# Key and value groups of a transformer layer in another order: K K V K K V, V stored group by group

## The chip, the cores and the metric

The program runs on all 8 cores of one Trainium2 chip. Every core computes the same amount of work on its own 1024 token positions, and the cores do not exchange data. The metric is device time in microseconds (us) of the slowest core, smaller is better. TensorE (PE in the profile) does the matrix products, VectorE (DVE) and ScalarE (ACT) copy, add and apply functions, GpSimd (POOL) and SyncE (SP) issue the transfers between device memory (HBM) and the on-chip memory (SBUF). POOL issues those that turn float32 into bfloat16 on the way.

## The reference

One layer of a decoder with three gated branches: block-sparse causal attention, a chunked gating unit (SGU) and a cross attention into 256 memory tokens. Cut to what matters here:

```python
proj = x @ w_in                         # x: (2, 4096, 2048)
q_a, k_a, v_a, z_a, u_g, v_g, z_g, q_c, z_c, g_logit = split(proj)
y_a = moba_attention(q_a, k_a, v_a) * silu(z_a)   # 8 heads of 128, blocks of 256 keys, best 3 past blocks + own
y_g = gelu(u_g) * (w_s_causal @ layer_norm(gelu(v_g)) + b_s) * silu(z_g)
mem_k, mem_v = mem @ w_mem_k, mem @ w_mem_v
y_c = softmax(q_c @ mem_k.T * scale) @ mem_v * silu(z_c)
merged = g0 * (y_a @ w_branch_attn) + g1 * (y_g @ w_branch_sgu) + g2 * (y_c @ w_branch_mem)
out = layer_norm(alpha * x + merged @ w_out)
```

A core needs the keys and values of all 4096 positions of its sequence, so beside its own 1024 it computes K and V for the other 3072.

## The kernel before

Each engine has a program written out by hand, and semaphores tie them together. An engine works through its program strictly in the written order, and so a wait holds up all that stands behind it on that engine. This holds for SP and POOL too, which issue the DMAs in the order of their programs.

The stages: the values of the gating unit, K and V of the core's own positions (up to about 183 us of the profile), then K and V of the other positions (the **groups**, 183 to 583 us), then eight attention heads, memory attention, the branch merge and the output.

**The groups.** The 3072 other positions come in 6 blocks of 512 (`xc`, two buffers, loaded by `load_xc`). A block has 6 groups: four of K (two heads each, 256 columns per matmul) and two of V (four heads each, 512 columns per matmul), numbered n = 0 to 35 over all blocks in the list `GROUPS`. A group is one 2x2 block product done with seven products instead of eight (`kv_product`, m = 0 to 6), and each product is 8 matmuls. So a K group has 56 matmuls of 256 columns, and a V group has 56 of 512. The seven products need sums of blocks of x (`sum_xc`, five per block of positions, on DVE) and of the weights (`sum_wk(0..3)` once per pair of heads, `sum_wv`), and the results are put together by ACT and DVE in the rows of lines 1010 to 1040 and 1338 to 1377. ACT copies two products aside ("s1", "s2") before PE may run product m = 3, and DVE makes the sum "w" before m = 4. A V group uses the whole width of the temporaries, so a group next to a V group waits until the last sum of its neighbour is done (`same_temps`).

In block 0 the order is V V K K K K, in the others K K K K V V.

**The stores.** A K group is put together in `kst[i % 2]` (two buffers) and SP stores it to `kT_scr` (256 pieces of 1 KB). Before ACT writes a K group into its buffer it waits for the store two K groups back (`st_k`, line 1031 is the copy behind that wait). The V groups of a block fill `vst` together, and SP stores it once per block to `v_scr`: 1056 KB in 1024 pieces of 1056 bytes, one for each head and partition.

**Memory tokens.** Eight times, in front of the groups in `MEMORY_AT` (7, 10, 13, ...), PE projects one slice of the memory tokens (`memory_kv`, 16 + 16 matmuls of 256 columns) with weights `mk` and `mv`. POOL streams them into slots 2 and 3 of the ring `ws`, one load of 512 KB each, as soon as the slice before has been used.

**POOL's list.** For every n, POOL's program has, in this order: at n = 5, 11, 17, 23 the wait for the end of group n and `load_xc` (2 MB as bfloat16); for n in `MEMORY_AT` the next `mk` and `mv`; for odd n the wait for the end of group n and one of 16 copies of `wo` into `wo_scr` (512 KB each).

**After the groups.** `xT`, the core's own x, has been stored to `xo_scr`, because its room holds the weight sums `wks` and the memory tokens `memT`. SP loads it back in four parts of 1 MB (semaphores `l_xr`) and PE waits for all four before it projects q, zg, u and z of head 0 (L648). The normalized SGU values are loaded back from `vn_scr` (2 MB) into the buffer of `xc[0]`. The weights u and z of head 0 go into slots 0 and 1, which lie in the room of `vst`, so POOL waits for the last V store (`st_v`), and the weights q and zg of head 1 wait until PE is done with u and z of head 0.

## Time and profile before

| | |
|---|---|
| time, median of 3 runs | 1665.36 us (1664.47 to 1669.9) |
| profiled execution | 1667.11 us, span 1665.6 us on core 2, the slowest |
| spans of cores 0 to 7 | 1661.5, 1645.8, 1665.6, 1649.3, 1646.6, 1660.6, 1643.5, 1658.9 us |
| PE busy | 1571.8 us, 94% of the span |
| DVE, ACT, POOL busy | 56%, 29%, 7% of the span |
| mean granted clock of TensorE on core 2 | 0.973 of full speed |

Times in a trace count from the start of the span. A row of waits tells which line of which engine stood still and what released it. A row of a timeline has the start, the length, the line and the operation, and in brackets the idle time ahead of it. A row of DMA issues has the size and the time from issue to landing. The span and what lies around it (1.5 us) make up the time of the execution.

### The profile page before, as it was taken

To read this page: it belongs to the slowest core of one execution; us is meant where nothing else is said; L and a number is where in the kernel's file an instruction comes from. 1 tells how busy PE (TensorE), PEld (TensorE's weight loads), DVE (VectorE), ACT (ScalarE), POOL (GpSimd) and SP (SyncE) were. 2 spreads that over 40 slices of the span, in tenths; PEclk is the share of its full clock that TensorE was granted. 3 is DMA by queue.
4 is the path that set the end of the run, shared out by engine and by line. 5 is a ranking of instruction groups with operands and counts; after the bars stand their busy time and mean duration, and the time that the engine had idled before them with its cause. 6 is when DMAs were issued, how large, how long until landed. Compare 5 with 4: busy or idle time off the path is not lost.

```text
span 1665.6 us, 26169 instructions; the slowest of 8 cores (1643.5 to 1665.6 us)
## 1 busy us (share of the span) xinstructions
PE 1571.8 (94%) x9128; PEld 837.3 (50%) x9128; DVE 928.5 (56%) x1695; ACT 482.9 (29%) x870; POOL 118.1 (7%) x227
## 2 busy tenths in 40 slices
PE   8999998977969879999999999999999999999997
PEld 3444475635556535666555554444444444444443
DVE  2875663433535325555555535576555665565488
ACT  2210122211222126767666632221212112111000
POOL 3100000000000000000000010011111111110000
PEclk8999999979889999999999999999999999999999
DMA  9997957648274676556666454334444454446722
GB/s 142 176 169 186 171 115 126 98 93 140 56 142 91 195 183 162 128 145 154 161 159 151 108 91 74 51 63 90 83 83 76 84 93 82 85 77 204 289 102 101
DMA packets 74831, 207.28 MB, mean 124 GB/s; under 512 B 9808, under 2 KB 35152, under 8 KB 68176
## 3 DMA queue, kind: packets, MB, share of 16 engines
q0 software_dynamic: 32112, 110.18, 40.7%
q1 hardware_dynamic: 42592, 95.43, 17.3%
q8 instruction: 77, 1.26, 0.3%
q14 instruction: 50, 0.41, 0.1%
HBM read 283.77 MB, written 40.37 MB: 195 GB/s over the span
## 4 chain that ended last, share of the span: by engine, by line
PE 75%; DMA 16%; DVE 4%; issue 2%; ACT 1%; POOL 1%; SPq 0%; DVEq 0%; ACTq 0%; POOLq 0%
PE ps L648 19%; PE ps L887 17%; PE ps L926 10%; PE ps L725 8%; DMA kT_scr<-R_P 7%; PE ps L935 6%; PE ps L728 5%; PE ps L783 4%; PE ps L761 4%; DMA R_MG<-wBvg 3%; DMA xo_scr<-R_XT 3%; DMA R_P<-tril 2%; DMA R_P<-wA 1%; PE ps L686 1%; DVE R_P L1195 1%
## 5 line engine op out<-in xcount | busy, mean ns | idle before, releaser
L648 PE MATMUL ps<-R_XT,R_P 128*128 128x512 bf16 x1536 | 387.7, 380 | 11.1 <-DMA R_P<-wA 10.9
L648 PEld LDWEIGHTS ps<-R_XT,R_P 128*128 128x128 bf16 x1536 | 147.3, 98 | 151.9 <-issue 13.8
L1063 ACT ACTIVATE R_P<-ps 128x512 bf16<-128x512 f32 (+2 forms) x320 | 169.0, 557 | 37.2 <-PE ps L761 28.6
L887 PE MATMUL ps<-R_XT,R_P 128*128 128x512 bf16 x768 | 169.8, 379 | 0.1
L926 PE MATMUL ps<-R_Y,R_P 128*128 128x512 bf16 x736 | 162.6, 379 | 0.0
L1441 DVE TENSOR_TENSOR R_P<-R_P 128x512 bf16<-128x512 bf16 (+2 forms) x336 | 114.0, 371 | 38.3 <-ACT R_P L1063 31.9
L887 PE MATMUL ps<-R_P 128*128 128x512 bf16 x576 | 128.6, 379 | 0.4 <-ACT R_MG L987 0.4
L887 PEld LDWEIGHTS ps<-R_XT,R_P 128*128 128x128 bf16 x768 | 75.1, 98 | 90.9 <-issue 0.6
L783 PEld LDWEIGHTS ps<-R_MG,R_P 128*128 128x128 bf16 x1152 | 89.0, 98 | 56.7 <-issue 1.3
L926 PEld LDWEIGHTS ps<-R_Y,R_P 128*128 128x128 bf16 x736 | 72.0, 98 | 86.9
L761 PE MATMUL ps<-R_P,R_MG 128*128 128x512 bf16 (+3 forms) x432 | 115.2, 309 | 0.0
L783 PE MATMUL ps<-R_MG,R_P 128*128 128x129 bf16 x1152 | 114.5, 220 | 0.0
L728 PE MATMUL ps<-R_P,R_Y 128*128 128x256 bf16 x576 | 72.2, 282 | 22.6 <-ACT otmp L1017 21.1
L887 PEld LDWEIGHTS ps<-R_P 128*128 128x128 bf16 x576 | 56.2, 98 | 68.6 <-issue 1.1
L728 PEld LDWEIGHTS ps<-R_P,R_Y 128*128 128x128 bf16 x576 | 57.5, 101 | 32.5 <-issue 24.1
L1338 DVE TENSOR_TENSOR otmp<-ps,otmp 128x256 f32<-128x256 f32 (+1 forms) x36 | 18.5, 513 | 91.2 <-PE ps L725 55.1
L725 PE MATMUL ps<-R_MG,R_P 128*128 128x512 bf16 x288 | 64.3, 379 | 0.0
L1350 DVE TENSOR_TENSOR R_P<-ps,otmp 128x256 f32<-128x256 f32 (+1 forms) x36 | 18.4, 512 | 77.4 <-ACT R_P L1031 70.7
L987 ACT ACT_TABLE_LOAD x28 | 35.9, 1283 | 85.0 <-PE ps L648 84.9
L1100 ACT COPY R_P<-ps 128x512 f32<-128x512 f32 x24 | 14.1, 586 | 159.3 <-PE ps L887 159.3
L1168 DVE TENSOR_TENSOR R_P<-ps,R_P 128x512 f32<-128x512 f32 x64 | 40.3, 685 | 34.3 <-PE ps L606 32.0
L728 PE MATMUL ps<-R_P,R_XT 128*128 128x256 bf16 x384 | 51.7, 289 | 8.0 <-DVE R_P L1315 8.0
(191 smaller groups left out, 2041.4 us busy)
## 6 DMA issues: line engine op xcount, KB each, us to landing
R_P<-wA POOLq DMA_DIRECT2D x96, 512.0 KB, 7.0
R_P<-wbr POOLq DMA_DIRECT2D x46, 256.0 KB, 5.6
v_scr<-R_P SPq DMA_DIRECT2D x8, 1056.0 KB, 25.3
R_MG<-v_scr SPq DMA_DIRECT2D x8, 1056.0 KB, 15.9
kT_scr<-R_P SPq DMA_DIRECT2D x32, 256.0 KB, 8.8
wo_scr<-wo POOLq DMA_DIRECT2D x16, 512.0 KB, 8.4
R_MG<-kT_scr SPq DMA_DIRECT2D x8, 1024.0 KB, 11.0
R_Y<-xc POOLq DMA_DIRECT2D x3, 2048.0 KB, 19.2
```

Source lines behind the costliest of these rows:

```text
L648: i = h.matmul(PS[bank_of[name]][:, :], lhsT=ws[sl][:, kc, :], rhs=xT[:, kc, half * 512:(half + 1) * 512], start=kc == 0, stop=kc == 15)
L725: i = h.matmul(PS[bank][:, :], lhsT=side[:, kc, 128 * g:128 * g + 128], rhs=rhs, start=first, stop=last, skip_group_check=m in (3, 4, 5))
L728: i = h.matmul(PS[bank][:, 0:256], lhsT=lhsT, rhs=side[:, kc, :], start=first, stop=last, skip_group_check=m in (3, 4, 5))
L761: i = h.matmul(PS[b][:, c:c + x1 - x0], lhsT=kt_sb[hd % 2][:, k:k + 128], rhs=qT[hd % 2][:, x0:x1], start=True, stop=True)
L783: i = h.matmul(PS[b][:, o:o + 129], lhsT=p[:, c:c + 128], rhs=vh_sb[hd % 2][:, k_pos(kg, r), 0:129], start=(ui, n, t) in OUT_FIRST, stop=( ...
L887: i = h.matmul(PS[bank][:, :], lhsT=gw[n % 2][:, w, kc, :], rhs=moving[:, kc, :], start=kc == 0 and m not in (3, 4, 5), stop=kc == 7, skip ...
L926: o = h.matmul(PS[b][:, :], lhsT=wbr_at(n)[:, f, kc, :], rhs=Y[:, br * 8 + kc, half * 512:(half + 1) * 512], start=kc == 0, stop=kc == 7)
L935: i = h.matmul(PS[b][:, :], lhsT=merged[:, kc, tt * 128:(tt + 1) * 128], rhs=wo_kc(q, kc), start=kc == 0, stop=kc == 15)
L987: h.activation(out=dst[:, half * 512:(half + 1) * 512], in_=PS[banks.of(name, c, half)][:, :], func=func).then_inc(act_proj.handle, act_pr ...
L1063: h.activation(out=pT[k % NP][:, 0:w], in_=PS[banks.of("s", hd, ui)][:, 0:w], func=AF.Exp, scale=SCALE_A).then_inc(act_exp.handle, act_exp ...
L1168: h.tensor_tensor(out=v, in0=PS[banks.of("vg", part, tt, half)][:, :], in1=v, op=ALU.add).then_inc(dve_vg.handle, dve_vg.up(part, tt, half))
L1441: h.tensor_tensor(out=v, in0=v, in1=m, op=ALU.mult).then_inc(dve_msk.handle, dve_msk.up(hd, ui) if end else dve_msk.up(hd, ui, n))
```

## The change

- `GROUPS` becomes V K K V K K in block 0 and K K V K K V in the others.
- The two V groups of a block use separate halves of `vst`, and each is stored when it is done: two stores of 528 KB, each of 1024 pieces of 528 bytes. `v_pos` maps the new order of tiles.
- The memory slices stand in front of groups 8, 11, 14, ..., 29 (each a V group).
- POOL's list: `load_xc` at n = 7, 11, 17, 23; the `wo` copies at other n.
- Own x comes back part by part: part 3 after group 30, part 0 after group 31, parts 1 and 2 after group 34. The SGU values come back after the store of group 32.
- The weights u and z of head 0 go into the room of K's first two weight tiles (slots 4 and 5) and are loaded after group 34. Slots 0 and 1 are first used by q and zg of head 1, which wait for the V stores only.
- The first group runs its seven products as 0, 1, 2, 6, 3, 4, 5. `sum_wk(0)` and `sum_wk(1)` stand in group 0, `sum_wk(2)` and `sum_wk(3)` in group 3. In the last group of a block three sums of the next x come ahead of "w", two behind it.

```diff
-            sl = 2 + i % 2 if i < 16 else (i + 2) % 4 if i < 20 else i % 4
+            sl = 2 + i % 2 if i < 18 else 4 + i % 2 if i < 20 else i % 4
...
-        GROUPS = [(0, "v", 0), (0, "v", 1)] + [(0, "k", i) for i in range(4)]
+        GROUPS = [(0, "v", 0), (0, "k", 0), (0, "k", 1), (0, "v", 1), (0, "k", 2), (0, "k", 3)]
         for bl in range(1, 6):
-            GROUPS += [(bl, "k", i) for i in range(4)] + [(bl, "v", i) for i in range(2)]
-        S_ORDER = (0, 1, 2, 3, 4, 5, 6)
-        MEMORY_AT = {7 + 3 * c: c for c in range(8)}
+            GROUPS += [(bl, "k", 0), (bl, "k", 1), (bl, "v", 0), (bl, "k", 2), (bl, "k", 3), (bl, "v", 1)]
+        MEMORY_AT = {8 + 3 * c: c for c in range(8)}
+        WO_AT = (1, 4, 7, 9, 10, 13, 14, 16, 19, 20, 22, 25, 26, 28, 31, 32)
...
             for n in range(34):
-                if n % 6 == 5 and n < 24:
+                if n in (7, 11, 17, 23):
                     e.wait_ge(pe_s, n, 6)
-                    load_xc(n // 6 + 2)
+                    load_xc(n // 6 + 1 if n == 7 else n // 6 + 2)
                 if MEMORY_AT.get(n, 7) < 7:
                     stream(("mk", MEMORY_AT[n] + 1), ("mv", MEMORY_AT[n] + 1))
-                if n % 2 == 1 and n >= 3:
-                    i = (n - 3) // 2
+                if n in WO_AT:
+                    i = WO_AT.index(n)
...
             stream(("q", 0), ("zg", 0))
-            e.wait_ge(st_v, 5)
+            e.wait_ge(pe_s, 34, 6)
             stream(("u", 0), ("z", 0))
+            for i in range(2):
+                e.wait_ge(st_v[i], 5)
...
             for n, (bl, kind, i) in enumerate(GROUPS):
+                if (bl, kind, i) == (5, "k", 3):
+                    e.wait_ge(pe_s, n, 6)
+                    reload_x(1)
+                    reload_x(2)
                 if kind == "k":
                     ...
-                elif i == 1:
+                else:
                     e.wait_ge(act_s, n, "12")
                     e.wait_ge(dve_s, n, "22")
-                    n0 = 8 + 4 * bl
-                    h.dma_start(out=v_d[:, :, n0:n0 + 4, :]..., in_=vst).then_inc(st_v.handle, st_v.up(bl, by=16))
+                    n0 = 8 + 4 * bl + 2 * i
+                    h.dma_start(out=v_d[:, :, n0:n0 + 2, :]..., in_=vst[:, :, 2 * i:2 * i + 2, :]).then_inc(st_v[i].handle, st_v[i].up(bl, by=16))
-                if (bl, kind, i) == (4, "v", 1):
+                if (bl, kind, i) == (5, "k", 0):
+                    e.wait_ge(pe_proj, "mv", 7, 1)
+                    reload_x(3)
+                if (bl, kind, i) == (5, "k", 1):
                     e.wait_ge(pe_s, n, 6)
-                    h.dma_start(out=R_Y[:, 8192:16384], in_=vn_s).then_inc(l_vn.handle, l_vn.up(by=16))
-                if (bl, kind, i) == (5, "k", 3):
-                    e.wait_ge(pe_proj, "mv", 7, 1)
-                    for j in range(4):
-                        h.dma_start(out=xT[:, 4 * j:4 * j + 4, :], in_=xo_s[:, 4 * j:4 * j + 4, :]).then_inc(l_xr[j].handle, l_xr[j].up(by=16))
+                    reload_x(0)
+                if (bl, kind, i) == (5, "v", 0):
+                    e.wait_ge(pe_s, 29, 6)
+                    h.dma_start(out=R_Y[:, 8192:16384], in_=vn_s).then_inc(st_vn.handle, st_vn.up("back", by=16))
...
-                for m in S_ORDER:
+                for m in range(7) if n else (0, 1, 2, 6, 3, 4, 5):
...
-                if n < 2:
-                    sum_wk(2 * n)
+                if n == 0:
+                    sum_wk(0)
+                if n % 6 == 5 and bl < 5:
+                    for m in (0, 1, 4):
+                        sum_xc(bl + 1, m)
...
                 if n % 6 == 5 and bl < 5:
-                    for m in range(3):
+                    for m in (2, 3):
                         sum_xc(bl + 1, m)
...
-                if n < 2:
-                    sum_wk(2 * n + 1)
+                if n == 0:
+                    sum_wk(1)
+                if n == 3:
+                    sum_wk(2)
+                    sum_wk(3)
...
-                if n % 6 == 5 and bl < 5:
-                    sum_xc(bl + 1, 3)
-                    sum_xc(bl + 1, 4)
```

## Rows read from the trace of the kernel before

**Rows 1.** Waits of PE, whole span: us in total, times, longest
```profile
PE ps L728 <- ACT otmp L1017: 49.5, 6, 14.9
PE ps L648 <- DMA R_P<-wA: 10.9, 2, 8.3
PE ps L728 <- DVE R_P L1315: 9.8, 4, 7.2
```

**Rows 2.** Stretches: blocks 0, 1, 2 to 4, 5, then head 0's projections
```profile
core 2: us, PE busy (x) PEld busy (x) DVE busy (x) ACT busy (x) POOL busy (x), PEclk, DMA share, GB/s
182.66:234.46 51.80, 49.26 (x337) 32.25 (x336) 39.04 (x65) 13.48 (x31) 2.11 (x4) 1.00 0.63 134
234.46:304.40 69.94, 59.77 (x407) 40.64 (x404) 32.43 (x67) 15.80 (x38) 4.25 (x8) 0.93 0.62 102
304.40:526.55 222.15, 176.49 (x1213) 120.66 (x1212) 87.99 (x178) 45.01 (x108) 11.65 (x22) 0.89 0.56 103
526.55:583.53 56.98, 51.94 (x338) 33.94 (x336) 26.59 (x59) 13.35 (x32) 2.63 (x5) 0.94 0.74 195
583.53:623.34 39.81, 28.87 (x149) 13.39 (x150) 8.73 (x23) 9.90 (x12) 3.19 (x6) 0.96 0.77 185
```

**Rows 3.** Timeline of PE in block 2: memory slice and start of a V group
```profile
351.18 3.66 PE L686 MATMUL ps<-R_XT,R_P 128*128 128x256 bf16 x32
354.68 1.89 PE L725 MATMUL ps<-R_P 128*128 128x512 bf16 x8
356.40 3.62 PE L725 MATMUL ps<-R_MG,R_P 128*128 128x512 bf16 x16
```

**Rows 4.** Waits of ACT, whole span: us in total, times, longest
```profile
ACT R_P L1031 <- DMA kT_scr<-R_P: 66.4, 5, 17.6
```

**Rows 5.** Timeline of POOL at the start of block 2
```profile
305.11 0.53 POOL L393 DMA_DIRECT2D R_P<-xc  x1 [24.06 <-PE ps L725]
305.62 0.53 POOL L417 DMA_DIRECT2D wo_scr<-wo  x1
313.18 0.53 POOL L390 DMA_DIRECT2D R_P<-wmk  x1 [7.03 <-PE ps L686]
```

**Rows 6.** Issues 305 to 314, then one V store at 211: us to landing
```profile
R_P<-xc POOLq DMA_DIRECT2D x1, 2048.0 KB, 18.6
wo_scr<-wo POOLq DMA_DIRECT2D x1, 512.0 KB, 23.3
R_P<-wmk POOLq DMA_DIRECT2D x1, 512.0 KB, 20.3
v_scr<-R_P SPq DMA_DIRECT2D x1, 1056.0 KB, 35.2
kT_scr<-R_P SPq DMA_DIRECT2D x1, 256.0 KB, 29.3
...
v_scr<-R_P SPq DMA_DIRECT2D x1, 1056.0 KB, 4.8
```

**Rows 7.** Stretches right after the wait of 14.9 us in block 2
```profile
345.23:348.59 3.36, 3.36 (x16) 2.38 (x17) 1.60 (x4) 0.37 (x1) 0.00 (x0) 0.50 0.23 78
348.59:351.18 2.59, 2.59 (x17) 2.01 (x16) 1.18 (x3) 0.46 (x2) 0.00 (x0) 0.67 0.00 0
```

**Rows 8.** Timeline of DVE: sums of K's weights, sums of x
```profile
206.91 0.68 DVE L1249 TENSOR_TENSOR R_XT<-R_Y 128x1024 bf16<-128x1024 bf16 x1
...
210.05 0.69 DVE L1367 TENSOR_TENSOR R_P<-ps,R_P 128x512 bf16<-128x512 f32 x1
...
299.17 3.49 DVE L1228 TENSOR_TENSOR R_P<-R_Y 128x2048 bf16<-128x2048 bf16 x3
```

**Rows 9.** Timeline of SP: own x reloaded, four issues
```profile
560.73 2.37 SPq L513 DMA_DIRECT2D R_XT<-xo_scr  x4
```

**Rows 10.** The first and the last of these four: us to landing
```profile
R_XT<-xo_scr SPq DMA_DIRECT2D x1, 1024.0 KB, 13.0
R_XT<-xo_scr SPq DMA_DIRECT2D x1, 1024.0 KB, 20.6
```

**Rows 11.** Core 6, the fastest: the same wo copy, us to landing
```profile
wo_scr<-wo POOLq DMA_DIRECT2D x1, 512.0 KB, 17.8
```

More of the change, by code:

```diff
@@ L141, in k_pos, with v_pos @@
     return g if r == 0 else 8 + 3 * g + r - 1
+def v_pos(g, r):
+    if r == 0:
+        return g
+    block, tile = divmod(3 * g + r - 1, 4)
+    return 8 + 4 * block + 2 * (tile % 2) + tile // 2
 def build(counts, places):
@@ L220, in build @@
         merged = R_MG[:, 0:16 * KB].rearrange("p (c t) -> p c t", c=16)
-        ws = [P(60 + 4 * i, 2048).rearrange("p (k n) -> p k n", k=16) for i in range(4)]
+        ws = [P(60 + 4 * i, 2048).rearrange("p (k n) -> p k n", k=16) for i in range(4)] + [wk_at(0), wk_at(1)]
         gv = P(0, 8192, F32).rearrange("p (t c) -> p t c", t=8)
@@ L291, in build @@
         l_xc = [sem("l_xc%d" % i) for i in range(2)]
-        l_ws = [sem("l_ws%d" % i) for i in range(4)]
+        l_ws = [sem("l_ws%d" % i) for i in range(4)] + l_wk[0:2]
         l_kt = [sem("l_kt%d" % i) for i in range(2)]
@@ L305, in build @@
         st_k = [sem("st_k%d" % i) for i in range(2)]
-        st_v, st_vn = sem("st_v"), sem("st_vn")
+        st_v, st_vn = [sem("st_v%d" % i) for i in range(2)], sem("st_vn")
         st_xo = [sem("st_xo%d" % i) for i in range(4)]
         l_xr = [sem("l_xr%d" % i) for i in range(4)]
-        l_vn = sem("l_vn")
         st_sel = sem("st_sel")
@@ L393, in load_xc @@
                 h.dma_start(out=xc[b % 2], in_=xc_d[b]).then_inc(l_xc[b % 2].handle, l_xc[b % 2].up(b, by=16))
-            e.wait_ge(st_vn)
+            e.wait_ge(st_vn, "out")
             load_xc(0)
@@ L483, in sp_program @@
             e.wait_ge(dve_ln, "vn", 7)
-            h.dma_start(out=vn_s, in_=R_Y[:, 8192:16384]).then_inc(st_vn.handle, st_vn.up(by=16))
+            h.dma_start(out=vn_s, in_=R_Y[:, 8192:16384]).then_inc(st_vn.handle, st_vn.up("out", by=16))
             for i in range(9):
@@ L494, in sp_program, with reload_x @@
                     st_vo[half].handle, st_vo[half].up(by=16))
+            def reload_x(j):
+                h.dma_start(out=xT[:, 4 * j:4 * j + 4, :], in_=xo_s[:, 4 * j:4 * j + 4, :]).then_inc(l_xr[j].handle, l_xr[j].up(by=16))
             for n, (bl, kind, i) in enumerate(GROUPS):
+                if (bl, kind, i) == (5, "k", 3):
+                    e.wait_ge(pe_s, n, 6)
+                    reload_x(1)
+                    reload_x(2)
                 if kind == "k":
@@ L526, in sp_program @@
                 e.wait_ge(st_vo[half])
-            e.wait_ge(st_v, 5)
+            for i in range(2):
+                e.wait_ge(st_v[i], 5)
             load_vh(0)
@@ L747, in pe_program @@
             transpose_sel(ALL8, 0)
-            e.wait_ge(l_vn)
+            e.wait_ge(st_vn, "back")
             mix(ALL8, 0)
@@ L1018, in act_program @@
                 if kind == "v":
-                    if i == 0 and bl >= 1:
-                        e.wait_ge(st_v, bl - 1)
+                    if bl >= 1:
+                        e.wait_ge(st_v[i], bl - 1)
                     e.wait_ge(pe_s, n, 3)
-                    h.copy(out=vst[:, 0:4, 2 + i, 0:128], in_=ps[1][:, :].rearrange("p (a b) -> p a b", a=4)).then_inc(act_s.handle, act_s.up(n, "21"))
+                    h.copy(out=vst[:, 0:4, 2 * i + 1, 0:128], in_=ps[1][:, :].rearrange("p (a b) -> p a b", a=4)).then_inc(act_s.handle, act_s.up(n, "21"))
                     e.wait_ge(pe_s, n, 4)
-                    h.copy(out=vst[:, 4:8, i, 0:128], in_=ps[2][:, :].rearrange("p (a b) -> p a b", a=4)).then_inc(act_s.handle, act_s.up(n, "12"))
+                    h.copy(out=vst[:, 4:8, 2 * i, 0:128], in_=ps[2][:, :].rearrange("p (a b) -> p a b", a=4)).then_inc(act_s.handle, act_s.up(n, "12"))
                 else:
@@ L1364, in dve_program @@
                 if kind == "v":
-                    if i == 0 and bl >= 1:
-                        e.wait_ge(st_v, bl - 1)
-                    h.tensor_tensor(out=vst[:, 0:4, i, 0:128], in0=ps[0][:, :].rearrange("p (a b) -> p a b", a=4), in1=ten.rearrange("p (a b) -> p a b", a=4), op=ALU.add).then_inc(
+                    if bl >= 1:
+                        e.wait_ge(st_v[i], bl - 1)
+                    h.tensor_tensor(out=vst[:, 0:4, 2 * i, 0:128], in0=ps[0][:, :].rearrange("p (a b) -> p a b", a=4), in1=ten.rearrange("p (a b) -> p a b", a=4), op=ALU.add).then_inc(
                         dve_s.handle, up("11"))
@@ L1373, in dve_program @@
                 if kind == "v":
-                    h.tensor_tensor(out=vst[:, 4:8, 2 + i, 0:128], in0=ps[3][:, :].rearrange("p (a b) -> p a b", a=4), in1=one.rearrange("p (a b) -> p a b", a=4), op=ALU.add).then_inc(
+                    h.tensor_tensor(out=vst[:, 4:8, 2 * i + 1, 0:128], in0=ps[3][:, :].rearrange("p (a b) -> p a b", a=4), in1=one.rearrange("p (a b) -> p a b", a=4), op=ALU.add).then_inc(
                         dve_s.handle, up("22"))
```

8 lines of the change are left out of this document (3 added, 5 removed).

## Prediction

> **What bounds the kernel now.** I read the waits of PE first, since PE is busy for 94% of the span and only its idle time and its pace can move the end. Nearly all of the idle time there lies in the groups: 49.5 us behind ACT's copy "s2" (six waits, up to 14.9 us), 9.8 us behind the memory slice's copy on DVE, and 10.9 us for weights of head 0 (two waits: 8.3 and so 2.6) [rows 1]. Then the stretches, to have each block's length [rows 2]: 51.8 us for block 0, 69.9 for block 1, 222.2 for blocks 2 to 4 (74.1 each), 57.0 for block 5, 39.8 from there to the end of the 8.3 us wait.
>
> Against this stands what PE needs. 32 matmuls of 256 columns take 3.50 us (351.18 to 354.68) and 8 of 512 take 1.72 [rows 3]. So a K group of 56 takes 6.1 us, a V group 12.1, a memory slice 3.5, a block 4 x 6.1 + 2 x 12.1 = 48.6, and 55.6 with two slices. Blocks 2 to 4 thus lose 18.5 us each.
>
> What they lose it to is seen one engine back: ACT waits at line 1031 for the store of an earlier K group, five times, up to 17.6 us [rows 4]. The store is late because of what is on the way with it. At the start of block 2 POOL issues the x of a later block (305.11), a copy of wo (305.62) and memory weights (313.18) [rows 5], and they land in that order, 18.6, 23.8 and 28.4 us after the first issue. The V store took 35.2 us beside them and 4.8 us at another place with an almost empty queue; the K store behind it on SP took 29.3 [rows 6]. Six loads of 512 KB in 28.4 us are 4.73 us each, while POOL's queue is full.
>
> A long wait costs twice: the granted clock after it is 0.50, the 1.2 GHz level, for the first 3.36 us, with 0.67 as the mean of the next 2.59 [rows 7]. These 32 matmuls take 3.50 us at full clock, so 2.4 us are lost after each long wait.
>
> **The change part by part.** All times below are for core 2.
>
> *Block 0: +5.3 us.* A group next to a V group waits until that V group's last sums are done, and now block 0 has more such neighbours. One `sum_wk` takes 3.1 us of DVE (206.91 to 210.05), three sums of x take 3.5 [rows 8]. In group 0 one `sum_wk` stands ahead of the last two sums, so these end some 4.2 us after the V group, where K's first three products cover 2.6 us: with two ACT copies about 2.4 us of wait in group 1. In group 3 two `sum_wk` (6.3 us) stand there, partly behind PE's remaining products: about 4.0 us in group 4. Group 5 is a short K group, and three sums of x now come ahead of "w": 2.1 us, with 0.9 left over for group 6. So block 0 takes 48.6 + 8.5 = 57.1, against 51.8. The product m = 6 ahead of m = 3 in group 0 covers the wait for `sum_wk(0)` there; without it PE would stand for that product's 1.7 us [rows 3].
>
> *K's store wait, and block 1: -11.2 us.* ACT wants a buffer back one K group and three products later, 6.1 + 2.6 = 8.7 us; with a V group between it is 20.8. In block 1 the x load is moved behind group 7, and the K stores ahead of it meet an empty queue. In blocks 2 to 4 K's store still runs behind a V store and lands at about 36 us of the block, and the buffer is wanted at 45 only because of the new wait below, which covers it. I take the waits at line 1031 as gone. Block 1 is 55.6 + 0.9 + 0.4 (two K groups behind V) + 0.3 (memory copy) + 0.8 (the same copy late behind the sums of x) + 0.7 (mv1, behind x, wo and mk1 in POOL's queue, just late) = 58.7, against 69.9.
>
> *Blocks 2 to 4: only -7.0 us together.* Here the change makes a new wait. Group 11 has both a `load_xc` and a memory slice, and so have 17 and 23. On POOL's list the wait for the end of the group comes first, then x, then mk and mv. So the weights of the slice in front of group 14 (20, 26) aren't issued when the slice before is done, but a V group later, at the start of the next block, behind 2 MB of x. They are needed two K groups on, at 2 x 6.1 + 0.2 = 12.4 us of the block. The x load is issued 0.7 us into it (304.40 [rows 2] to 305.11 [rows 5]), the fifth load of 512 KB behind that issue landed at 23.8 and the sixth at 28.4 [rows 5, 6]. So mk lands at 24.5: PE waits 12.1. Then 16 matmuls at half clock take 3.4 [rows 7], until 27.9, mv lands by 29.1, and its 16 take 2.6: some 30.5 in place of 12.4 + 3.5 = 15.9. I take 14.6 us lost per block. Bounds: on core 6 the same fifth load lands at 0.5 + 17.8 = 18.3 [rows 11], for 6.6 of wait; on core 2 with the sixth place for mk, 16.7. A block is 55.6 + 0.4 + 0.3 + 0.8 + 14.6 = 71.7, three are 215.1, against 222.2.
>
> *Block 5 and head 0: -3.5 us.* The groups take 48.6 + 0.4 = 49.0 us with no memory slice. Gone are the waits for the weights of head 0: 2.6 (u and z no longer wait for the V store) and 8.3 with some 2 us of slow clock (q and zg of head 1 no longer wait for u and z; issued after the V stores, they have 28 us). New is a wait for own x. Parts 1 and 2 are issued 12 us before the groups end, where the four parts had 23 us and landed 13.0 to 20.6 us after issues over 2.4 us [rows 9, 10]: the first beside POOL's loads, the other 3 MB in about 9.8 us, 3.3 per MB. Now they stand on SP's queue behind the store of V group 32, the 2 MB of SGU values and a K store. POOL gets wo, q, zg at 24.7 us of the block and u, z at 37.0: five loads, full until 24.7 + 5 x 4.73 = 48.8 with the issue. The V store starts at 25.9. It has 1024 pieces, as the whole store had, so I take its time by pieces: 35.2 us beside loads, 4.8 without. By 48.8 it has done 0.65 of them, and lands at 50.5. The SGU values land 6.5 later (2 MB at 3.3), the K store 0.5, parts 1 and 2 another 6.5: 64.0. PE waits 15.0 from 49.0. Bounds: if the store costs by bytes, 17.6 us, it lands at 43.5, x at about 58, a wait of 9; if nothing of it is slowed, x is there in time, 0; at the full 35.2 us, 25. I take 15, since pieces are what is left the same. 2.4 of slow clock follow. Then q, zg, u and z take 39.8 - 8.3 - 2.6 = 28.9. So 49.0 + 15.0 + 2.4 + 28.9 = 95.3 stands against 57.0 + 39.8 + 2.0 = 98.8: -3.5. Parts 3 and 0, after groups 30 and 31, run while POOL has one load at most, and cost nothing.
>
> That POOL's loads hold up SP's small pieces is told by the store's 35.2 against 4.8 us [rows 6]. The Trainium skill says why this can be ("DMA: Bandwidth & Descriptors", section "Queues, rings and completion order"): each DMA engine goes round the queues and takes one packet of each. By that rule a store cut in two with pieces half as long takes as many turns for each half as for the whole, which speaks against this part of the change; by the rule x comes at 64.0, and with bytes as the price at 58, that is 6 us less.
>
> The two early loads of u and z, the reused semaphores and the order of tiles cost nothing: the loads run below V group 35 and PE's wait for x, and without that cover they would cost the 9.5 us that POOL needs for two. Behind head 0's projections PE stays the bound as before.
>
> **The sum.** +5.3 - 11.2 - 7.0 - 3.5 = -16.4 us. The profiled execution took 1667.1 us (span 1665.6 and 1.5 around it), 1.7 above the median, so I forecast 1665.4 - 16.4 = 1649 us for the median.
>
> **The rivals.**
>
> *The stores aren't held back by their pieces, own x is there nearly in time.* For it: its parts 0 and 3 go early, and 2 MB alone need 6.5 of the 12 us. Against it: the K store's 29.3 us for 256 pieces [rows 6]. The wait of 15 and its 2.4 fall to between 0 and 5: 1634 us in the middle. The same page's section on the anatomy of a DMA gives 2 us and the bytes at 436 GB/s, 3.2 us for half a V store as an estimate; no row here beside a full queue is near it.
>
> *The memory weights come in time all the same*, because mk and mv overtake x. Against it: the landings in the order of issue, here seen at one block [rows 6]. It gives 3 x 14.6 less, 1605; but K group 15 would then want its buffer at 31 us, with the V store ahead of it landing at 36, so 5 us a block come back: 1620 us.
>
> *Slower:* POOL's loads get slower, since SP's doubled V pieces take turns with them all along the blocks. Each load sits five deep ahead of PE's wait in three blocks and five deep ahead of own x: 20 loads' time on the path. The point from which it decides is 1.1 us more per load (22 us), 5.8 in place of 4.73; at 6.2 the time is 1678 us. For it: cores differ as much already, the fifth at 18.3 on core 6 and 23.8 on core 2 [rows 6, 11]. Against it: x took 18.6 us with the V store beside it, little over core 2's usual pace.
>
> *No change:* the wait at line 1031 partly stays, 4 to 6 us a block, because V group 11's store (17, 23) and K's behind it land only when POOL's queue is empty: 1665 us.
>
> **How the numbers follow.** About 0.3% (5 us) is what a measurement of this kernel can tell from no change. Forecast 0.58, own range 1639 to 1662; own x in time 0.16; weights in time 0.08; slower 0.11; no change 0.07. The range 1618 to 1670 leaves out some of the weights' case and nearly all of the slower one: under 2 in 10. Faster than 1660.4: 0.54 of the forecast's, 0.16 and 0.08, 0.78. Within 0.3%: 0.04 and 0.07, 0.11. Slower: 0.11.
>
> **What would show it.** Right: no wait of ACT at line 1031 over 2 us; three waits of PE at the memory slice (L686) on a load of wmk, of 10 to 13 us, with the granted clock at 0.50 behind them; one at the first projection (L648) on the reload of xT, 9 to 20 us; blocks of about 57, 59, 72, 72, 72 us; no wait for weights in head 0. Wrong: L686 without waits; L648 starting right at the end of group 35; the V half store landing in under 10 us beside POOL's loads; a wait at line 1031 that stays.

## The result, and the profile after

| | before | after |
|---|---|---|
| time, median of 4 runs each | 1666.98 us (1664.47 to 1669.9) | 1651.91 us (1650.83 to 1653.16) |
| after / before, 95% interval | | 0.9909 (0.9889 to 0.9929) |
| profiled execution | 1667.11 us, span 1665.6 us on core 2 | 1650.83 us, span 1649.3 us on core 6 |

The change makes the kernel 0.9% faster; 1649 us were forecast, within 1618 to 1670. The sum came out almost as worked out, but of its four terms three were off by 5 to 8 us, and the errors cancelled. Each kernel is read on its slowest core: core 2 before, core 6 after. Four cores are some 16 us slower than the other four in both kernels, and which four changes from run to run; the lengths below thus compare two cores of the slow kind. In the new kernel lines 648, 686, 725, 728, 1017 and 1031 are 669, 707, 746, 749, 1038 and 1052. Runs that one die disturbed are left out of all ratios.

First the waits of PE over the whole span of the new kernel (us in total, times, longest), which answer to [rows 1]:

```profile
PE ps L707 <- DMA R_P<-wmk: 29.7, 4, 10.7
PE ps L669 <- DMA R_XT<-xo_scr: 12.7, 1, 12.7
PE ps L746 <- DVE R_P L1334: 6.5, 8, 1.3
...
PE ps L749 <- ACT otmp L1038: 6.4, 2, 3.9
PE ps L707 <- DMA R_P<-wmv: 3.2, 1, 3.2
PE ps L749 <- DVE otmp L1360: 2.1, 1, 2.1
```

The 49.5 us behind ACT's copy have shrunk to 6.4, both of block 0. ACT no longer waits for any K store at line 1052, where there were five waits up to 17.6 us [rows 4], and the waits for wA are gone. In their place stand two that did not exist before: memory weights (29.7 us) and own x (12.7 us).

The same stretches as in [rows 2], now on core 6: block 0, block 1, blocks 2 to 4, block 5, and from there to where the first projections of head 0 are done:

```profile
core 6: us, PE busy (x) PEld busy (x) DVE busy (x) ACT busy (x) POOL busy (x), PEclk, DMA share, GB/s
182.19:245.04 62.85, 54.17 (x335) 34.81 (x337) 44.33 (x72) 13.34 (x31) 2.64 (x5) 0.92 0.55 101
245.04:308.67 63.63, 57.54 (x402) 39.72 (x404) 30.43 (x62) 16.10 (x38) 3.19 (x6) 0.97 0.64 104
308.67:515.71 207.04, 173.20 (x1201) 119.44 (x1212) 89.56 (x177) 45.72 (x108) 12.77 (x24) 0.93 0.67 115
515.71:564.50 48.79, 48.58 (x333) 32.57 (x335) 24.43 (x55) 13.75 (x32) 3.18 (x6) 1.00 0.82 170
564.50:609.13 44.63, 31.03 (x148) 14.18 (x151) 8.37 (x22) 8.36 (x11) 2.12 (x4) 0.85 0.90 229
```

Against [rows 2]. The last row holds 2.0 us more for before, as the forecast did (slow clock behind the wait of 8.3 us): what follows these stretches took 1042.3 us there and 1040.2 here.

| | before | after | difference | forecast |
|---|---|---|---|---|
| block 0 | 51.8 | 62.9 | +11.1 | +5.3 |
| block 1 | 69.9 | 63.6 | -6.3 | -11.2 |
| blocks 2 to 4 | 222.2 | 207.0 | -15.1 | -7.0 |
| block 5, head 0 | 98.8 | 93.4 | -5.4 | -3.5 |
| sum | 442.7 | 426.9 | -15.7 | -16.4 |

Where the waits stand shows the timeline of PE (start, length, line, and in brackets the idle time ahead, with what ended it):

```profile
199.75 3.55 PE L749 MATMUL ps<-R_Y 128*128 128x256 bf16 x16 [2.51 <-ACT otmp L1038]
...
229.89 3.00 PE L749 MATMUL ps<-R_Y 128*128 128x256 bf16 x16 [3.93 <-ACT otmp L1038]
...
240.77 1.87 PE L749 MATMUL ps<-R_Y 128*128 128x256 bf16 x8 [2.06 <-DVE otmp L1360]
...
291.86 3.50 PE L707 MATMUL ps<-R_XT,R_P 128*128 128x256 bf16 x16 [3.18 <-DMA R_P<-wmv]
...
331.72 5.94 PE L707 MATMUL ps<-R_XT,R_P 128*128 128x256 bf16 x32 [10.66 <-DMA R_P<-wmk]
...
577.17 12.94 PE L669 MATMUL ps<-R_XT,R_P 128*128 128x512 bf16 x47 [12.67 <-DMA R_XT<-xo_scr]
```

The first three are block 0, at 2.5, 3.9 and 2.1 us against 2.4, 4.0 and 2.1 forecast. The wait for mk at 331.72 returns in blocks 3 and 4, with 10.2 and 7.8 us. The length of the first row tells something more: 16 matmuls of 256 columns, 1.75 us at full clock (half of the 3.50 in [rows 3]), took 3.55. The granted clock right behind four of these waits, which answers to [rows 7]:

```profile
199.75:203.30 3.55, 3.55 (x18) 2.54 (x19) 1.52 (x4) 0.37 (x1) 0.00 (x0) 0.52 1.02 187
229.89:232.89 3.00, 3.00 (x18) 2.25 (x18) 1.52 (x4) 0.37 (x1) 0.00 (x0) 0.61 0.60 180
331.72:335.20 3.48, 3.48 (x16) 2.23 (x16) 0.00 (x0) 0.00 (x0) 0.00 (x0) 0.50 1.02 187
577.17:580.60 3.43, 3.43 (x9) 1.23 (x10) 0.00 (x0) 0.00 (x0) 0.06 (x1) 0.50 0.91 225
```

The clock (after the PEld, DVE, ACT and POOL columns) is at 0.5, the 1.2 GHz level, behind the 12.7 and 10.7 us, but also at 0.52 behind a wait of only 2.5 us. A short wait doesn't always have this behind it. All eight cores have these three waits of block 0 in the same execution, and on core 4 the first one is followed by full clock (1.00):

```profile
198.53 1.91 PE L749 MATMUL ps<-R_Y 128*128 128x256 bf16 x16 [2.51 <-ACT otmp L1038]
```

So it is on cores 5 and 7; on the other five the 2.5 us are followed by slow clock. Behind the 3.9 us all eight are slow, behind the 2.1 us all but core 3.

Last the landings. At the start of block 2 POOL issued x, mk and mv, and SP the half store of V and a K store behind it (us from issue to landing), answering to [rows 6]:

```profile
R_P<-xc POOLq DMA_DIRECT2D x1, 2048.0 KB, 18.2
v_scr<-R_P SPq DMA_DIRECT2D x1, 528.0 KB, 31.1
R_P<-wmk POOLq DMA_DIRECT2D x1, 512.0 KB, 21.7
R_P<-wmv POOLq DMA_DIRECT2D x1, 512.0 KB, 24.6
kT_scr<-R_P SPq DMA_DIRECT2D x1, 256.0 KB, 25.7
```

And in block 5, where SP issued the store of V group 32 (541.07), the SGU values (541.48), a K store (547.39), and parts 1 and 2 of own x (from 552.49, mean of two), answering to [rows 10]:

```profile
R_Y<-vn_scr SPq DMA_DIRECT2D x1, 2048.0 KB, 24.7
R_XT<-xo_scr SPq DMA_DIRECT2D x2, 1024.0 KB, 22.8
v_scr<-R_P SPq DMA_DIRECT2D x1, 528.0 KB, 18.6
...
kT_scr<-R_P SPq DMA_DIRECT2D x1, 256.0 KB, 23.2
```

Half a V store takes 31.1 us beside POOL's loads, hardly less than the whole one took before (35.2, on another core and with a copy of wo among the loads). In block 5 the transfers ahead of own x land one behind the other, at 559.7 (V), 566.2 (SGU values) and, with both parts of x there, 577, 12.7 us after the groups end at 564.50.

### The profile page after: what moved, and what is told of

Read it like the earlier page. It is cut to its first block, busy times and chain, and to the rows that moved or that the text cites. A ratio compares the mean times of both kernels' runs of the same rounds, so it can differ in the third digit from the quotient of the medians.

```text
span 1649.3 us, 26056 instructions; the slowest of 8 cores (1630.6 to 1649.3 us)
## 1 busy us (share of the span) xinstructions
PE 1560.2 (95%) x8973; PEld 835.4 (51%) x9128; DVE 931.2 (56%) x1695; ACT 483.9 (29%) x870; POOL 118.2 (7%) x227
## 4 chain that ended last, share of the span: by engine, by line
PE 86%; DMA 8%; DVE 2%; issue 2%; ACT 1%; POOL 0%; DVEq 0%; SPq 0%; ACTq 0%; POOLq 0%
PE ps L669 20%; PE ps L908 18%; PE ps L947 10%; PE ps L746 6%; PE ps L749 6%; PE ps L956 6%; PE ps L804 4%; DMA R_P<-wmk 4%; PE ps L782 4%; PE ps L645 3%; PE ps L653 3%; PE ps L707 2%; DMA R_P<-wmv 2%; PE ps L635 1%; DMA R_XT<-xo_scr 1%
## 5 line engine op out<-in xcount | busy, mean ns | idle before, releaser
L669 PE MATMUL ps<-R_XT,R_P 128*128 128x512 bf16 x1427 | 364.9, 381 | 15.9 <-DMA R_XT<-xo_scr 12.7
L669 PEld LDWEIGHTS ps<-R_XT,R_P 128*128 128x128 bf16 x1472 | 141.2, 98 | 147.7 <-issue 17.1
L1084 ACT ACTIVATE R_P<-ps 128x512 bf16<-128x512 f32 (+2 forms) x320 | 168.8, 557 | 28.3 <-PE ps L782 16.4
L908 PE MATMUL ps<-R_XT,R_P 128*128 128x512 bf16 x753 | 168.9, 379 | 0.9
L908 PEld LDWEIGHTS ps<-R_XT,R_P 128*128 128x128 bf16 x768 | 74.9, 98 | 91.1 <-issue 0.6
L782 PE MATMUL ps<-R_P,R_MG 128*128 128x512 bf16 (+3 forms) x416 | 108.8, 305 | 0.0
L707 PE MATMUL ps<-R_XT,R_P 128*128 128x256 bf16 x256 | 36.8, 313 | 32.9 <-DMA R_P<-wmk 29.7
L749 PE MATMUL ps<-R_P,R_Y 128*128 128x256 bf16 x576 | 66.8, 273 | 0.0
L749 PEld LDWEIGHTS ps<-R_P,R_Y 128*128 128x128 bf16 x576 | 55.8, 98 | 7.0
L398 POOL DMA_DIRECT2D R_P<-wA x46 | 24.3, 530 | 455.6 <-PE ps L669 429.1
## 6 DMA issues: line engine op xcount, KB each, us to landing
R_MG<-v_scr SPq DMA_DIRECT2D x8, 1056.0 KB, 15.1
```

The costliest lines, as they stand in the source:

```text
L669: i = h.matmul(PS[bank_of[name]][:, :], lhsT=ws[sl][:, kc, :], rhs=xT[:, kc, half * 512:(half + 1) * 512], start=kc == 0, stop=kc == 15)
L707: i = h.matmul(PS[b][:, 0:256], lhsT=ws[sl][:, kc, :], rhs=memT[:, kc, :], start=kc == 0, stop=kc == 15)
L749: i = h.matmul(PS[bank][:, 0:256], lhsT=lhsT, rhs=side[:, kc, :], start=first, stop=last, skip_group_check=m in (3, 4, 5))
L782: i = h.matmul(PS[b][:, c:c + x1 - x0], lhsT=kt_sb[hd % 2][:, k:k + 128], rhs=qT[hd % 2][:, x0:x1], start=True, stop=True)
L908: i = h.matmul(PS[bank][:, :], lhsT=gw[n % 2][:, w, kc, :], rhs=moving[:, kc, :], start=kc == 0 and m not in (3, 4, 5), stop=kc == 7, skip ...
L1084: h.activation(out=pT[k % NP][:, 0:w], in_=PS[banks.of("s", hd, ui)][:, 0:w], func=AF.Exp, scale=SCALE_A).then_inc(act_exp.handle, act_exp ...
```

## The experiments

Ratios are against the kernel before, run on the same chip in the same session, with 95% intervals; the change itself stands at 0.9909. The sessions differ, so a few us between two of these kernels are told by the rows and not by the times, where the intervals overlap.

**Memory weights ahead of x on POOL's list.** Where x and a slice's weights fall on the same group:

```diff
+                if MEMORY_AT.get(n, 7) < 7:
+                    stream(("mk", MEMORY_AT[n] + 1), ("mv", MEMORY_AT[n] + 1))
                 if n in (7, 11, 17, 23):
                     e.wait_ge(pe_s, n, 6)
                     load_xc(n // 6 + 1 if n == 7 else n // 6 + 2)
-                if MEMORY_AT.get(n, 7) < 7:
-                    stream(("mk", MEMORY_AT[n] + 1), ("mv", MEMORY_AT[n] + 1))
```

> The changed kernel with two entries of POOL's list swapped: the next mk and mv come ahead of the wait for the group's end and of load_xc (n = 11, 17, 23), all else as it is. Theory A, POOL's order makes the new wait: the waits of PE at the memory slice ahead of groups 14, 20 and 26 (10.7, 10.2 and 7.8 us) go, and with them the slow clock behind them (2.4, 1.5 and 2.3 us): 35 us less than the changed kernel's 1651.9, 1617 us. Rival B, the K store wait takes over (5 us in each of three blocks, as my forecast had it): 1632 us, with waits of ACT at the first K copy on the kT store. Rival C, the slices wait for something else than their place behind x: 1652 us, waits unchanged.

1621.1 us, ratio 0.9719 (0.9655 to 0.9782): 30 us less than the change for exchanging two statements. Waits of PE on its slowest core:

```profile
PE ps L669 <- DMA R_XT<-xo_scr: 13.4, 1, 13.4
PE ps L749 <- ACT otmp L1038: 10.0, 4, 3.9
...
PE ps L804 <- DMA R_MG<-v_scr: 4.1, 1, 4.1
```

The three waits for mk in blocks 2 to 4 are gone. Of the rival's fear, that K's buffers then run out, only 0.5 and 3.0 us are seen (the two added waits at L749; ACT waits 9.1 us for K stores). So the new wait cost the change about two thirds of what it could have won. A V load in head 0 is awaited now; it comes back below.

**Own x ahead of the SGU values** (their reload moved behind parts 1 and 2):

```diff
                     reload_x(1)
                     reload_x(2)
+                    h.dma_start(out=R_Y[:, 8192:16384], in_=vn_s)...
...
-                if (bl, kind, i) == (5, "v", 0):
-                    e.wait_ge(pe_s, 29, 6)
-                    h.dma_start(out=R_Y[:, 8192:16384], in_=vn_s)...
```

> The changed kernel with the reload of the SGU values (2 MB) issued behind parts 1 and 2 of own x in place of ahead of them. Theory A, what stands ahead of x in SP's queue delays it: x lands 6.5 us earlier (2 MB at 3.3 us), PE waits some 6 us in place of 12.7 before head 0, 1645 us; the SGU values still land ahead of the mixing step, which comes 17 us after the first projection. Rival B, x is slow because of POOL's loads of u and z beside it, whatever stands ahead: the wait stays within 2 us of 12.7, 1652 us. Rival C, the mixing step now waits: the 6.5 us come back there.

1646.8 and 1650.2 us, ratio 0.9887 (0.9821 to 0.9953), no different from the change. The timeline of PE shows why:

```profile
568.26 12.89 PE L667 MATMUL ps<-R_XT,R_P 128*128 128x512 bf16 x48 [5.72 <-DMA R_XT<-xo_scr]
...
609.44 0.59 PE L802 MATMUL ps<-R_MG,R_P 128*128 128x129 bf16 x4 [5.92 <-DMA R_MG<-v_scr]
```

The wait for x fell from 12.7 to 5.7 us, as theory A had it, and PE stands 5.9 us for V of head 0 instead. Rival C had seen that the time would come back, but at the mixing step.

**Own x ahead of the SGU values and of V group 32's store** (both moved behind parts 1 and 2, in the same way):

> The changed kernel with the store of V group 32 and the reload of the SGU values both issued behind parts 1 and 2 of own x. Theory A: at 552.5 SP's queue holds one landed K store only, the two parts take 3.3 to 4.7 us each and land at 559 to 562, ahead of the end of group 35 (564.5). The wait of 12.7 us and 2 us of slow clock go: 1637 us. Rival B, POOL's loads of u and z hold x up: it lands at 567 or later, a wait of 3 us or more stays, 1641 us or more. Rival C, the V values, stored later, come late for head 0 (the load of V for head 0 waits for both V stores): a wait at the first weighted sums, up to 10 us back.

1650.6 us, ratio 0.9897 (0.9856 to 0.9938). The wait for x is 3.8 us, that for V 7.2, as rival C had it. The two transfers behind the latter, V of head 0 (issued at 598.20) and, ahead of it, the store of the selection (584.51):

```profile
R_MG<-v_scr SPq DMA_DIRECT2D x1, 1056.0 KB, 8.0
...
sel_scr<-R_P SPq DMA_DIRECT2D x1, 32.0 KB, 11.6
```

In the change's kernel the 32 KB of the selection took 2.7 us, with one load of POOL's beside them. On SP's list V of head 0 stands behind that store, because the masks that wait for it come first. The gain was given back there, 40 us on.

**V's half store in 128 pieces of 4224 bytes** (another layout of the scratch, loads in head 0 in pieces of 528 bytes):

```diff
-h.dma_start(out=v_d[:, :, n0:n0 + 2, :]..., in_=vst[:, :, 2 * i:2 * i + 2, :])
+h.dma_start(out=v2_d[2 * bl + i]..., in_=vst[:, i]...)
```

> The changed kernel with the V groups' temporaries and scratch laid out so that a half store is 128 pieces of 4224 bytes in place of 1024 of 528, the same bytes; the load of V for a head then is 1536 pieces of 528 bytes and 128 of 2112 in place of 128 long ones. Theory A, beside POOL's loads a store costs by its pieces: the half store issued with the x load lands in under 12 us (29 to 31 now), K's store behind it in under 15 (23 to 26 now), the store of group 32 in under 10 (18.6), and own x 8 us or more earlier, so 5 us of wait or less: 1640 us. Rival B, it costs by its bytes or lands when POOL's queue has drained: landings within 20% of now, 1652 us. Rival C, the loads of V in short pieces come late for the heads: waits of PE at the weighted sums, 1655 us or more.

1653.8 us, ratio 0.9907 (0.9867 to 0.9947). Issues at 303 to 310, block 2:

```profile
R_P<-xc POOLq DMA_DIRECT2D x1, 2048.0 KB, 19.2
v_scr<-R_P SPq DMA_DIRECT2D x1, 528.0 KB, 19.0
...
kT_scr<-R_P SPq DMA_DIRECT2D x1, 256.0 KB, 21.2
```

The same bytes in an eighth of the pieces land 12.1 us earlier, with the load that was issued just ahead (322.2 and 322.1), and no longer after all of POOL's. So the count of pieces does set when a store lands beside a full queue, though far from in proportion. The Trainium skill has each DMA engine go round the queues packet by packet, a packet being several pieces ("DMA: Bandwidth & Descriptors", section "Queues, rings and completion order"). These rows agree in so far as the landing depends on how the store is cut; how many pieces make a packet here no run shows. For the end it was worth nothing: group 32's store landed in 8.8 us instead of 18.6, but x's wait only fell to 11.4, as the transfers behind it took longer in its place. And POOL's loads paid for the earlier stores: the four slow cores wait 32.6 to 35.4 us in all for mk, where the change's wait 29.6 to 32.4.

**Head 0's u and z as before** (after the V stores, in slots 0 and 1):

```diff
-            sl = 2 + i % 2 if i < 18 else 4 + i % 2 if i < 20 else i % 4
+            sl = 2 + i % 2 if i < 16 else (i + 2) % 4 if i < 20 else i % 4
...
-            e.wait_ge(pe_s, 34, 6)
-            stream(("u", 0), ("z", 0))
             for i in range(2):
                 e.wait_ge(st_v[i], 5)
+            stream(("u", 0), ("z", 0))
```

> Head 0's u and z weights are put back as they were: after the last V store, in slots 0 and 1, so that q and zg of head 1 wait for u and z to be used. Theory A (the prediction's step that took 8.3 + 2 us of slow clock + 2.6 us out of head 0): the wait for q of head 1 returns behind the wait for own x, at about 8 us with 2 us of slow clock, and the median rises by 8 to 13 us, to 1660 to 1665. Rival B: the wait for own x (12.7 us) has given POOL the time for u and z, and the wait for u is hidden; only a smaller one for q of head 1 is left, 0 to 4 us: 1652 to 1657.

1651.0 us, ratio 0.989 (0.9833 to 0.9946): no change, where theory A wanted 8 to 13 us more. PE in head 0:

```profile
569.23 12.57 PE L668 MATMUL ps<-R_XT,R_P 128*128 128x512 bf16 x48 [6.35 <-DMA R_XT<-xo_scr]
...
607.10 1.44 PE L668 MATMUL ps<-R_XT,R_P 128*128 128x512 bf16 x3 [7.11 <-DMA R_P<-wA]
```

The wait for q of head 1 did return (7.1 us), but the wait for x fell by as much (12.7 to 6.35), since u and z no longer pass beside it. Both expectations had overlooked this. The prediction's own sum, done with three loads on POOL's queue in place of five, comes to 6.4 us too, but by another way: it has group 32's store land earlier, where it took 18.6 us in both kernels. What came sooner is behind it, the SGU values (22.3 us from issue in place of 24.7) and parts 1 and 2 of x (16.0 in place of 22.8). So the new room for u and z, taken alone, is worth nothing here.

**The weight sums of block 0 in other places on DVE's list**:

```diff
@@ ahead of "w"
+                if n == 3:
+                    sum_wk(2)
@@ ahead of "b-w"
+                if n == 0:
+                    sum_wk(1)
+                if n == 3:
+                    sum_wk(3)
@@ behind "c+s"
-                if n == 0:
-                    sum_wk(1)
-                if n == 3:
-                    sum_wk(2)
-                    sum_wk(3)
```

> In block 0 the weight sums on VectorE are put elsewhere: the second one of group 0 ahead of the group's subtraction of w, the third ahead of group 3's first sum, the fourth ahead of its subtraction of w. Theory A (a wait of 2 to 4 us costs its length and some 1.7 us of slow clock behind it): the waits of PE at the starts of groups 1 and 4 (2.5 and 3.9 us) fall to about 1.1 and 0, block 0 (62.9 us) falls to 56 to 58, and the median to about 1645. Rival B (only the wait's own length is lost): block 0 falls by 5.3 to 57.6 at most, with the 16 matmuls behind each place as slow as before. Rival C (VectorE is the bound of block 0, and the wait turns up at another product): block 0 stays at 61 to 63 and the median at 1652.

1640.7 us, ratio 0.9828 (0.9722 to 0.9935). Stretches: block 0, then right behind the waits in groups 1 and 5:

```profile
179.85:233.72 53.87, 50.77 (x335) 33.14 (x337) 44.00 (x72) 13.43 (x31) 2.63 (x5) 0.97 0.74 139
195.73:199.22 3.49, 3.49 (x32) 3.13 (x33) 2.47 (x7) 0.74 (x2) 0.00 (x0) 1.00 1.17 155
229.43:232.90 3.47, 3.47 (x19) 2.53 (x20) 3.37 (x6) 0.37 (x1) 0.00 (x0) 0.56 0.62 151
```

The wait in group 1 fell from 2.5 to 0.8 us, that in group 4 from 3.9 to nothing: 5.6 us of idle time. Block 0 fell by 9.0 (62.9 to 53.9), so 3.4 were slow clock, 1.7 for each wait, as in theory A. Behind the 0.8 us the granted clock is 1.00, behind the 2.1 us that are left 0.56. The ratio's interval alone would not tell this kernel from the change; the stretch does.

**V stored whole once a block, all else as in the change:**

> The new order of groups and the reload of own x in four parts stay, but V is stored whole, once a block, after its second V group. Theory A (a store costs by its number of pieces, so that two half stores cost SP's queue twice): nothing of group 32's store stands ahead of the SGU values and own x; the reload of the SGU values (24.7 us) lands in 17 or less, the wait for own x falls from 12.7 to 4 to 7 us, but V's one buffer makes ScalarE wait at the first V group of blocks 2 to 5 for a store that takes 31 to 35 us, 0 to 5 us a block. Sum: 1645 to 1655. Rival B (the half stores are what keeps the blocks free of waits for V): ScalarE's waits come to 5 us and more in each block with their slow clock, 1660 to 1675. Rival C (the time of own x is set by the loads on POOL's queue and not by the store ahead of it): the wait for own x stays over 11 us.

1645.3 and 1649.8 us, ratio 0.9867 (0.9756 to 0.9979). The V store of block 1, issued at 301.88, and then own x:

```profile
v_scr<-R_P SPq DMA_DIRECT2D x1, 1056.0 KB, 37.6
...
R_XT<-xo_scr SPq DMA_DIRECT2D x2, 1024.0 KB, 14.6
```

Twice the bytes in the same 1024 pieces take 37.6 us in place of 31.1. With no store of group 32 ahead of it own x is awaited for 6.1 us instead of 12.7; 2.5 us come back as a wait for V. Two things are mixed in this: the SGU values no longer stand behind that store on SP's list and are issued 14.5 us into block 5 (531.27) in place of 25.8 (541.48). ACT waits 9.5 us in all for V's one buffer, twice, up to 5.1 us, with no more than 1.1 us of it reaching PE at any place. As theory A had it, storing V group by group buys nothing that the end shows; the interval does not tell whether it costs some.

**All that helped, and V of head 0 ahead of the selection's store on SP's list** (behind its waits for the V stores; one copy of wo also went from group 7 to 8):

```diff
-            store_sel(h, e, 0)
-            for m in range(3):
-                load_mask(0, m)
...
             load_vh(0)
+            store_sel(h, e, 0)
+            for m in range(3):
+                load_mask(0, m)
```

> All that helped, together: memory weights ahead of the later x on POOL's list, the store of V group 32 and the SGU values behind own x's parts, the weight sums moved, one copy of wo issued a group later, and the load of V of head 0 ahead of the selection's store on SP's list. Theory A (what the earlier two moves of own x won was lost again only because V of head 0 stood behind the selection's store): from 1621.6 with the weights first, 6 less for block 0, 9 to 12 less for own x (13.4 to 4 or less, and its slow clock), 3 to 4 less for V of head 0: 1600 to 1607, with no wait for V of head 0 over 1 us. Rival B (SP's queue is busy by itself at that place, and the time comes back as a wait for V, the masks or the SGU values): 1612 to 1618.

1613 us, ratio 0.9658 (0.9586 to 0.973), within rival B's 1612 to 1618; of the waits that B named only the one for the masks came. PE on its slowest core:

```profile
315.98 3.57 PE L751 MATMUL ps<-R_Y 128*128 128x256 bf16 x16 [15.80 <-ACT otmp L1040]
...
534.57 13.39 PE L671 MATMUL ps<-R_XT,R_P 128*128 128x512 bf16 x48 [3.56 <-DMA R_XT<-xo_scr]
...
574.11 0.39 PE L806 MATMUL ps<-R_MG,R_P 128*128 128x129 bf16 x4 [3.17 <-DVE R_P L1466]
```

The waits for x and V are at 3.6 and nothing, but the masks are 3.2 us late (the selection's store took 14.0 us behind V), and in block 2 the old K store wait is back, on this core 3 alone: wo's copies after groups 8, 9 and 10 met the memory weights, V group 8's store took 34.0 us and the K store behind it 42.6.

**Two of those copies moved to block 0** (`WO_AT` = 1, 2, 4, 5, 10, ... in place of 1, 4, 8, 9, 10, ...):

> As the kernel with all moves, but the two copies of wo issued after groups 8 and 9 go two groups of block 0 earlier (after groups 2 and 5), where POOL's queue has room. Theory A (the wait of 15.8 us in block 2 came from the store of V group 8 and K's store behind it, which 2.5 MB of loads and copies on POOL's queue held until 312): the V store lands ten and more us earlier, the wait and its 1.8 us of slow clock are gone on the slow cores, and the time falls from 1613 to 1594 to 1598. Rival B (it came from the memory weights of two slices alone, which the earlier issue brings together there): a wait of 4 to 6 us stays on the slow cores, 1601 to 1606.

1608.9 us, ratio 0.9637 (0.9599 to 0.9675). The 15.8 us are gone, as theory A had it, and still only 4 of the 15 to 19 us hoped for came through. More could hardly come: the time is that of the slowest core, and without a wait of this length cores 6, 0 and 4 of the kernel with all moves stood at 1609.6, 1608.0 and 1606.6 us, against 1612.2 on core 3. ACT still waits 12.4 us for K's stores on core 4, up to 3.7 of which reach PE. After the groups PE waits again, at other places:

```profile
519.79 10.52 PE L671 MATMUL ps<-R_XT,R_P 128*128 128x512 bf16 x48 [1.76 <-DMA R_XT<-xo_scr]
...
535.10 0.36 PE L682 MATMUL ps<-kmb,R_P 128*128 128x16 bf16 x8 [4.80 <-DVE R_P L1292]
...
565.45 0.59 PE L806 MATMUL ps<-R_MG,R_P 128*128 128x129 bf16 x4 [4.69 <-DVE R_P L1466]
```

DVE, which copies q of head 0 at line 1292, had itself waited 15.4 us for the last K store, which frees the room. That store stands behind the SGU values on SP's list.

**The sums of x in group 5 one place later each** (three behind "s1-w", two behind "c+s"):

> The same, and the sums of x in group 5 stand one place later each on VectorE's list: three behind the subtraction of w and not ahead of its addition, two behind the last weight sums. Theory A (the wait of 2.1 us in group 5 is these three sums, and it costs its 2.1 us and 1.2 of slow clock): 3 us less than the kernel with the early copies of wo, 1591 to 1595. Rival B (the sums are then late for block 1, and the same 2 to 3 us stand at the end of group 5 or at the start of group 6): no difference, within 1 us.

1609.2 us, ratio 0.9645 (0.9601 to 0.9689). Rival B holds: the 2.1 us in group 5 are gone, and group 6 waits for the sums of x (1.95 us) and right after for ACT's copy (1.73 us).

**The SGU values behind the last K store**, on top of the early copies of wo:

```diff
                     store_v(32, 5, 0)
-                    h.dma_start(out=R_Y[:, 8192:16384], in_=vn_s)...
                 if kind == "k":
                     ...
+                    if (bl, i) == (5, 3):
+                        h.dma_start(out=R_Y[:, 8192:16384], in_=vn_s)...
```

> As the kernel with the early copies of wo, but the SGU values come back after the last store of K, and not ahead of it. In that kernel VectorE waited 15.4 us for this K store before it could copy q of head 0 into its room, and TensorE stood 4.8 us at the selection's matmul. Theory A (the K store was late for the 2 MB of SGU values ahead of it): it lands some 6 us earlier, the 4.8 us wait is gone, and the time falls by 3 to 5 us below that kernel's 1609. Rival B (the stretch is bound by what SP and POOL have to move there, in whatever order): the selection's store and masks are as late as before, the wait of 4.7 us for the masks grows by what the other one loses, or the SGU values make TensorE wait at the mixing, and the time stays within 2 us.

1603.8 us, ratio 0.9604 (0.9583 to 0.9625), the lowest time here, but the interval overlaps those of the last three. The K store lands at 527.2 instead of 534.1, and the 4.8 us are gone, as in theory A. Part of them came back, as in rival B: on the slowest core of this kernel own x is awaited for 5.0 us and the masks for 5.7, where the slowest core without this move had 1.8 and 4.7. Over all eight cores of the profiled executions the waits at the selection fell from a mean of 3.9 to 0.2 us, those for the masks rose from 3.9 to 6.2, and those for x stayed at 2.7. So the move is worth some 1.4 us by these waits; the 5 us between the two medians are not shown to be its doing.

## Why the prediction was right, and where it was not

*K's store wait at line 1031.* Right, and it is the change's gain: all five waits of ACT, up to 17.6 us, are gone. The reason given held too: K's store still took 25.7 us behind a V store at the start of block 2, but its buffer is wanted late enough.

*Block 0, +5.3 forecast, +11.1 found.* The step that failed is the sum 48.6 + 8.5. The three waits came as worked out (2.5, 3.9 and 2.1, in sum 8.5), but the block took 62.9 - 48.6 - 8.5 = 5.8 us more. Of these 5.0 are slow clock behind the waits: the 32 matmuls behind the first two took 5.16 and 5.15 us in place of 3.50 [rows 3], the 24 behind the third 4.27 in place of 2.63. The other 0.8 us are not placed. The prediction had charged slow clock to long waits only, with the 14.9 us of [rows 7] as its row. The kernel with the sums moved shows it: 5.6 us of idle time taken away gave 9.0. The trace before had a row of this kind, on core 2, at a granted clock of 0.50:

```profile
241.12 1.87 PE L728 MATMUL ps<-R_P,R_Y 128*128 128x256 bf16 x8 [1.38 <-DVE otmp L1338]
```

Eight such matmuls take 0.87 us at full clock. But the cost isn't certain: on cores 4, 5 and 7 the wait of 2.5 us cost its own length only. What decides this the runs don't show.

*Block 1, -11.2 forecast, -6.3 found.* The term of 0.7 for mv behind x, wo and mk was too small: 1.1 us for mk and 3.2 for mv, with 16 matmuls at 3.50 us in place of 1.75 behind them.

*The new wait for memory weights.* Right in mechanism, place and cause: three waits at the memory slice, and the kernel with the weights first takes them away and wins 30 us. The size was too large, 12.1 against 10.7, 10.2 and 7.8 us; the term that was off is mk's landing, taken from core 2's slow pace (23.8 after the first issue), where core 6 had 22.2. And the further 1.2 us for mv fell away, since mv landed before mk's matmuls at half clock were done. A block without the wait was put at 55.6 + 1.5 = 57.1; in the kernel with all moves it measures 57.35 from one such start to the next (424.87 to 482.22).

*Own x.* Wait of 15.0 forecast, 12.7 found, in the right place, but two terms inside it missed and made up for each other. The store of group 32 landed 44.0 us into block 5, not at 50.5: there the price by bytes (43.5) was nearer, though in block 2 the half store took nearly as long as a whole one. The SGU values then took 6.5 us, as forecast, and K's store and the two parts 11.0 where 7.0 were allowed. Neither price, by pieces or by bytes, fits both places: with 128 pieces block 2's store lands 12.1 us sooner, yet own x only 1.3. What decided the wait was all that passed at that time. Two loads less on POOL's queue took 6.3 us off it, the SGU values behind it 7.0, group 32's store as well another 1.9. The 3.2 us that the prediction estimated for half a V store are near the 4.1 that one took alone (at 516.75) and far from the 31.1 beside POOL's loads. The Trainium skill states the formula behind that estimate for transfers that POOL issues ("DMA: Bandwidth & Descriptors", section "Anatomy of one DMA — SWDGE (gpsimd) path"); the V store is SP's.

*The weights of head 0.* No wait for them, as forecast. But "cost nothing" was wrong for the early loads of u and z: they sit in own x's wait with 6.3 us, as much as they save. The sum wasn't hurt, because it counted them among the five loads.

The four errors, +5.8, +4.9, -8.1 and -1.9 us, add to +0.7. That the total fits is luck in part. Of the rivals, the slower loads did not come (mk landed 22.2 us after x's issue, between the 18.3 and 23.8 of the two cores before), and weights in time needed the one exchange on POOL's list.

What stays open: why the four slow cores load more slowly (mk waits of 6.0, 5.1 and 4.9 us on core 0 against 10.7, 10.2 and 7.8 on core 6 in one run). In all four runs of the new kernel one core of each pair 0 and 1, 2 and 3, 4 and 5, 6 and 7 is slow; in the profiled one these four wait 29.6 to 32.4 us in all for mk, the others 16.0 to 17.5. Open is also what a store costs beside a full queue in between the two sizes of pieces tried.

## What to carry to other kernels

When a wait goes, look at what else the same edit put in one place on an in-order list of transfers: here two loads that had been apart came to share a group, and their order alone was worth 30 us. A transfer pulled forward on a busy queue often only trades waits; follow the chain to the next consumer (x, then V, then the last K store, then the masks) before you count the gain. Look at all cores before you hope for a gain on one: a wait of 15.8 us that one core had alone brought 4 us. And count the slow clock behind short waits of TensorE as a cost that may come: some 1.7 us behind 2.5 us of wait on five of eight cores.
